# Banded and neighbourhood attention: one fp32 product with the values, replaced by three fp32r products of split operands

### What does this kernel compute?

```python
# windowed: 8 query heads, 2 key/value heads, head size 64, per block of 128 queries
m = (jnp.abs(kj - qi) <= WINDOW) & (pos_k >= 0) & (pos_k < S)      # three blocks of keys
m = jnp.concatenate([m, ctx_mask], axis=1)                         # and all 256 context keys
m_ = jnp.maximum(jnp.max(s, axis=-1, keepdims=True), sk)
e = jnp.exp(s - m_)
p = e / (jnp.sum(e, axis=-1, keepdims=True) + jnp.exp(sk - m_))
out = jnp.einsum('bhgqk,bkhd->bqhgd', p, v)

# neighbourhood: 8 heads, head size 64, grid 16 x 64; 8 rows x 16 columns of keys, with a bias, and the context
s = jnp.einsum('bqhd,bkhd->bhqk', q, k) * (q.shape[-1] ** -0.5) + bias[None]
p = jax.nn.softmax(jnp.where(mask, s, -jnp.inf), axis=-1)
out = jnp.einsum('bhqk,bkhd->bqhd', p, v)
```

### Which lines change?

The flag `split` of `attend`, true only for the latent stage, becomes `three` and now governs only how the scores are made. The split of exponentials and values, three products, a second exponential on ScalarE, a subtraction on DVE for each step, and a LAG of 3 in place of 2, hold for all three stages.

```diff
-    split = parts == "three"
-    PT, LAG = 4, 3 if split else 2
+    three = parts == "three"
+    PT, LAG = 4, 3
...
-        if split:
-            vh, vl = sb("vh", [P, 2, NT, v_width + 1], F32R), sb("vl", [P, 2, NT, v_width + 1], F32R)
-            ph, pl = sb("ph", [P, PT, BANK], F32R), sb("pl", [P, PT, BANK], F32R)
+        vh, vl = sb("vh", [P, 2, NT, v_width + 1], F32R), sb("vl", [P, 2, NT, v_width + 1], F32R)
+        ph, pl = sb("ph", [P, PT, BANK], F32R), sb("pl", [P, PT, BANK], F32R)
...
-                    if split:
-                        pe.wait_ge(s.lo, nth(i, x))
-                        if x % NS == 0:
-                            pe.wait_ge(s.vl, i * 2 + p + 1)
-                    else:
-                        pe.wait_ge(s.ex, nth(i, x))
+                    pe.wait_ge(s.lo, nth(i, x))
+                    if x % NS == 0:
+                        pe.wait_ge(s.vl, i * 2 + p + 1)
...
-                    prods = ((vh, ph), (vl, ph), (vh, pl)) if split else ((v_sb, pt_sb),)
+                    prods = ((vh, ph), (vl, ph), (vh, pl))
...
-                    if split:
-                        nc.scalar.activation(pt_sb[:, x % PT, 0:t.n * P], scores(x)[:, 0:t.n * P], ACT.Exp).then_inc(s.pf, 1)
-                        nc.scalar.activation(ph[:, x % PT, 0:t.n * P], scores(x)[:, 0:t.n * P], ACT.Exp).then_inc(s.ex, 1)
-                    else:
-                        nc.scalar.activation(pt_sb[:, x % PT, 0:t.n * P], scores(x)[:, 0:t.n * P], ACT.Exp).then_inc(s.ex, 1)
+                    nc.scalar.activation(pt_sb[:, x % PT, 0:t.n * P], scores(x)[:, 0:t.n * P], ACT.Exp).then_inc(s.pf, 1)
+                    nc.scalar.activation(ph[:, x % PT, 0:t.n * P], scores(x)[:, 0:t.n * P], ACT.Exp).then_inc(s.ex, 1)
...
-                        if split and x % NS == 0:
+                        if x % NS == 0:
                             values_high(i, x // NS)
...
-                        if split and not (first and x == 0):
+                        if not (first and x == 0):
                             low_part(i - 1 if x == 0 else i, x - 1)
-                        if split and x % NS == 1:
+                        if x % NS == 1:
                             values_low(i, x // NS)
```

More of the change, by code:

```diff
@@ L1349, in sb @@
             return st.enter_context(nc.sbuf_tensor(f"{name}_{nm}", shape, dt))
-        D = MLA_QK if split else HD
-        if split:
+        D = MLA_QK if three else HD
+        if three:
             q_sb, k_sb = sb("q", [D + 1, 2, 2, TOK], F32R), sb("k", [D + 1, 2, 2, TOK], F32R)
@@ L1444, in fetch @@
                         wait_then_store(sp, s.pv, (i - 1) * V + (p + 1) * NS, s.mk)
-                    more = (None, None) if split else (q_top[0:D, p], k_top[0:D, p])
+                    more = (None, None) if three else (q_top[0:D, p], k_top[0:D, p])
                     load_head(sp, i, p, (q_sb[:, p], k_sb[:, p], v_sb[:, p, :, 0:v_width], *more), s.ld0 if p == 0 else s.ld1, s.lf0 if p == 0 else s.lf1)
@@ L1487, in rough @@
                         more = [m for m in rough_added(p, piece) if c <= m[0] < c + n]
-                        r = D if split else 2 * D
+                        r = D if three else 2 * D
                         mm = pe.matmul(rough_scores()[:, c:c + n], q_sb[0:r, p, 0, piece.q * P:(piece.q + 1) * P],
@@ L1507, in score @@
                     out = scores(x)[:, 0:t.n * P]
-                    prods = ((1, 0), (0, 1)) if split else ((0, 0),)
-                    r = D if split else 2 * D
+                    prods = ((1, 0), (0, 1)) if three else ((0, 0),)
+                    r = D if three else 2 * D
                     if x % NS == 0:
@@ L1577, in _ @@
             def _(act):
-                if split:
-                    act.wait_ge(s.vone, 1)
+                act.wait_ge(s.vone, 1)
                 def extreme_row(i, b, free):
@@ L1738, in _ @@
                 walk(dve, PAIRS, pair)
-                if split:
-                    low_part(PAIRS - 1, V - 1)
+                low_part(PAIRS - 1, V - 1)
                 for b in after(LAG + 1):
```

### What did one profiled run look like?

The page is one execution under the profiler, slowest core; times in us unless marked ns, Lnnn a source line. Parts: engine busy times, 40 slices in busy tenths (PEclk is TensorE's granted clock), DMA queues, the critical chain, the costliest instruction groups (busy, mean ns, idle before and its releaser), DMA issues. The chain is left out here.

```text
span 3952.5 us, 47916 instructions
## 1 busy us (share of the span) xinstructions
PE 3590.1 (91%) x17932; PEld 2879.1 (73%) x17932; DVE 2003.9 (51%) x2906; ACT 1296.8 (33%) x2312; POOL 171.2 (4%) x186
## 2 busy tenths in 40 slices
PE   8687889696899999999997979699799889999999
PEld 2476766586788888888885858577577688888887
DVE  2474355586664444434454445588654373333333
ACT  2353234465441111111114535466433351111111
POOL 0210020000120000000001100000000020000000
PEclk9898989898999999999998989799899999999999
DMA  8345464441332222212213344422444331111112
GB/s 309 102 150 174 127 134 97 98 107 59 94 89 65 65 69 60 60 54 68 68 43 133 133 160 136 120 67 58 95 90 106 97 104 46 45 49 48 50 53 69
DMA packets 439684, 370.72 MB, mean 94 GB/s; under 512 B 103509, under 2 KB 382437, under 8 KB 434405
## 3 DMA queue, kind: packets, MB, share of 16 engines
q1 hardware_dynamic: 439525, 368.61, 32.8%
HBM read 280.86 MB, written 87.69 MB: 93 GB/s over the span
## 5 line engine op out<-in xcount | busy, mean ns | idle before, releaser
L2036 DVE SCALAR_TENSOR_TENSOR xT<-ps,mods,xT 128x1024 f32<-128x1024 f32 x192 | 189.4, 1014 | 424.0 <-PE ps L2250 424.0
L2250 PE MATMUL ps<-e_gh,e_w2h 128*128 128x512 f32 x1280 | 356.8, 377 | 5.9 <-DVE e_w2l L2492 3.6
L2250 PE MATMUL ps<-e_gl,e_w2h 128*128 128x512 f32 x1280 | 352.8, 373 | 0.0
L2250 PE MATMUL ps<-e_gh,e_w2l 128*128 128x512 f32 x1280 | 352.3, 373 | 0.0
L2542 DVE TENSOR_TENSOR e_plain<-e_plain 128x1280 f32<-128x1280 f32 (+1 forms) x64 | 86.9, 1358 | 479.6 <-ACT e_plain L2407 479.6
L2250 PE MATMUL ps<-e_hl,e_w1h 128*128 128x512 f32 (+1 forms) x1200 | 327.2, 370 | 0.0
L2250 PE MATMUL ps<-e_hh,e_w1l 128*128 128x512 f32 (+1 forms) x1200 | 327.2, 370 | 0.0
L2250 PE MATMUL ps<-e_hh,e_w1h 128*128 128x512 f32 (+1 forms) x1200 | 327.1, 370 | 0.0
L2407 ACT ACTIVATE e_plain<-ps 128x1280 f32<-128x1280 f32 (+1 forms) x64 | 72.7, 1135 | 758.5 <-PE ps L2250 757.0
L2250 PEld LDWEIGHTS ps<-e_gh,e_w2h 128*128 128x128 f32 x1280 | 225.0, 190 | 55.3 <-DVE e_gl L2546 8.0
L2250 PEld LDWEIGHTS ps<-e_gh,e_w2l 128*128 128x128 f32 x1280 | 226.3, 190 | 43.5
(11 more groups left out here) (349 smaller groups left out, 7458.8 us busy)
## 6 DMA issues: line engine op xcount, KB each, us to landing
e_raw<-in_mlp_w SPq DMA_DIRECT2D x64, 512.0 KB, 4.2
e_raw<-in_mlp_w SPq DMA_DIRECT2D x128, 256.0 KB, 3.0
aw<-in_ada_w SPq DMA_DIRECT2D x12, 2048.0 KB, 8.2
e_raw<-in_w_out SPq DMA_DIRECT2D x48, 512.0 KB, 3.8
rstd<-in_ada_w SPq DMA_DIRECT2D x64, 384.0 KB, 3.4
qkC<-pc_stage SPq DMA_DIRECT2D x72, 192.0 KB, 2.7
hT<-pa_hb SPq DMA_DIRECT2D x10, 1024.0 KB, 5.4
qkA<-pa_stage SPq DMA_DIRECT2D x20, 512.0 KB, 3.2
```

The source lines that it names most:

```text
L2036: ins = k.nc.vector.scalar_tensor_tensor(out=x, in0=ps, scalar=k.mods[:, layer, gate, bass.ds(n, 1), w], in1=x, op0=ALU.mult, op1=ALU.add)
L2250: mm = pe.matmul(k.ps[:, SB * (e % 2) + b, 0:n], w[:, e % 2, f], m[:, f, c0:c0 + n], start=(f == 0 and x == 0), stop=(f == nf - 1 and x == 2))
```

### What were the times without the change?

| | |
|---|---|
| median of 3 runs | 3950.14 us (3949.11 to 3957.3) |
| profiled execution | 3954.3 us, span 3952.5 us |
| PE busy | 3590.1 us, 91% |
| DVE busy | 2003.9 us, 51% |
| ACT busy | 1296.8 us, 33% |
| first to last exponential of `ab` | 510.3 to 699.2 us |
| first to last exponential of `ac` | 2551.5 to 2825.9 us |
| first to last exponential of `ad` | 2862.0 to 3098.7 us |

### Faster or slower?

About level: a run takes 0.22% less time than it did.

The kernel after takes 3944.0 us (median of 11 runs, 3942.3 to 3949.6), the kernel before 3957.3 us over 11 runs beside it (3943.9 to 3959.0). The ratio is 0.9978 with a 95% interval of 0.9968 to 0.9987: faster by 0.22%, which is 8.7 us of 3957. The ratio goes with the means of the runs, which are 8.9 us apart; the medians are 13.3 apart, since single executions of the kernel before spread over 15 us. The profiled execution of after took 3944.0 us.

The account below looks back on a forecast made before the run. TensorE was taken to set the pace in both stages before, DVE in the banded stage after. Banded 15 us slower and neighbourhood about 13 us faster made about +2 us: 3953 us, range 3930 to 3980.

Parts of the forecast that it names:

- within 0.2%: Whole kernel: the forecast case of a time within 0.2% of the kernel before, chance 0.34.
- TensorE's saving: Banded and neighbourhood stages: 0.19 us less per step of 512 columns, about 15 and 19 us.
- DVE takes over: Banded stage: DVE needs 188 us, more than TensorE's 170, and idles in six of sixteen steps; 15 us slower.
- ScalarE has room: Both changed stages: the second exponential added on ScalarE fits its spare time; no size given.

### Why was the prediction wrong?

**The two changed stages came out near the forecast, in sum.** The prediction said that the banded stage would be 15 us slower and the neighbourhood stage 13 us faster, sum +2. The traces gave +18.8 and -16.0 between first and last exponential, sum +2.8. Both parts missed by 3 to 4 us, and that the misses cancel in the sum is luck.

**The step that failed was the silent one: that nothing else moves.** The sum added two stages and took all other code as fixed. But the latent projection (from its first load of a tile to its last), 1500 us later and unchanged, took 187.3 us after the change against 195.3 and 198.0 in two traces of before, and the hand-over behind the banded stage (from its last exponential to the first of the differential attention) 31.2 against 34.7 and 32.5. These 12 us turn +2.8 into -9.0, and the measured change is -8.7 us (ratio 0.9978, interval 0.9968 to 0.9987). By this sum the kernel would have been within 0.2% without them, on the slow side. They come with the change in the banded stage: with that alone the projection took 187.0 us, with the neighbourhood stage alone changed 197.7.

**The cause of the 9 us in the projection is where TensorE's instruction fetches fall.** The windows view of before over four tiles of the projection shows what TensorE executes (products and loads, then the other engines):

```profile
2375.80:2463.10 87.30, 82.59 (x515) 71.91 (x514) 49.44 (x93) 46.09 (x108) 7.39 (x20) 0.98 0.46 133
```

That is (515 + 514) / 4 = 257 instructions per tile, and one fetch of 16,384 bytes per tile, so the fetch comes at nearly the same point of every tile. An fp32 product leaves two loads and two products in the trace, three fp32r products leave three of each: two instructions more per step, in 32 steps of a pair of heads, in three copies of the loop body, so 2 x 32 x 3 = 192, three quarters of a fetch of 256. In the later tiles of before the fetch fell 12 to 16 us behind the tile's load, as the first stores of the tile's results were issued; after the change it fell 17 to 20 us behind it. The store of the values took 2.7 us to land before, 2.5 in its second trace, and 2.1 after (medians of ten). ScalarE, which refills the buffers that those stores empty, waited for them 17.0 us before and 11.7 us after, 3.4 and 1.7 us at the longest, and TensorE waits for ScalarE. With more waits the granted clock was lower as well, 0.90 and 0.88 in the two traces of before against 0.91, and TensorE's same work took 3 to 5 us more of the 8 to 11. With the kernel before lengthened by 192 TensorE instructions ahead of the banded stage, the projection took 188.0 us, that store 2.1 us, and the kernel ran at 0.9977 of before, though that total is not all explained: the added instructions made the banded part itself 11 to 13 us longer. With the kernel after lengthened by 64 more, one whole fetch in all, the projection took 195.3 us, that store 2.6 us, and the kernel was back at 1.0001 of before. How one fetch makes the stores late was not measured.

The hand-over, 2.4 us of the 12, goes with the fetches too: in the four traces with a projection of 195 us or more (before twice, the neighbourhood stage alone changed, the lengthened kernel after) a fetch of 16,384 bytes starts 9.4 to 10.2 us behind the last exponential of the banded stage, and the hand-over takes 32.5 to 34.7 us. In the other seven there is none in the first 43 us, and it takes 31.1 to 31.6. What waits there was not followed up.

In the Trainium skill, "Runtime: NRT & Kernel Launch", section "Instruction fetch mechanics", an engine refills its instruction memory in blocks of 16 KiB, 256 instructions, over a DMA queue of its own, and the cost of crossing a block is "mostly hidden". The trace agrees on size and cadence (16,384 bytes, one per 257 instructions). On the cost the measurement decides: the place of the fetch in a tile makes 7 to 11 us of difference in this stage, which has one fetch per tile.

**TensorE's saving was right in the neighbourhood stage and too large in the banded one.** The prediction took 0.87 us for the fp32 product at 512 columns and 0.68 for three fp32r ones, and so 19 us less work for TensorE in the neighbourhood stage and 15 in the banded one. In the banded stage TensorE's busy time fell from 179.5 us between first and last exponential to 171.4, by 8 us, and to 169.9 with both new operations cut to 8 columns. Why it is not 15 stays open. In the neighbourhood stage TensorE had been busy 235.2 of 236.7 us, and 218.0 of 220.9 after: 16 of the 19 us arrived, 3 more than forecast. DVE was busy there for 179 of 221 us and did not become the limit.

**In the banded stage the size was nearly right (15 forecast, 19 measured), the reason half right.** The prediction said that DVE takes over with 188 us of work, and that ScalarE has room. The subtractions and splits did take 74 us of DVE, where the prediction had 71. But they overlap a little with the instructions around them (in the rows below the maximum starts at 605.34, the subtraction ahead of it ends at 605.42), and DVE's busy time rose by only 59.5 us, from 117.3 to 176.8 in windows around the stage. Between first and last exponential DVE was busy for 172.6 of 209.3 us, ScalarE for 130. Neither is full; they are in series. For each step TensorE's scores pass through two exponentials and then the subtraction, and DVE, working in order, cannot turn to the next maximum before the second exponential of the step before is there. The timeline of the kernel after shows it:

```profile
603.61 0.60 ACT L1598 ACTIVATE ab_pt<-ps 128x512 f32<-128x512 f32 x1 [0.36 <-PE ps L1520]
...
604.06 0.33 PE L1488 MATMUL ps<-ab_k,ab_q 128*128 128x256 f32 x1
604.11 0.59 ACT L1599 ACTIVATE ab_ph<-ps 128x512 fp32r<-128x512 f32 x1
...
604.73 0.69 DVE L1707 TENSOR_TENSOR ab_pl<-ab_pt,ab_ph 128x512 fp32r<-128x512 f32 x1 [1.59 <-ACT ab_ph L1599]
...
605.34 0.42 DVE L1663 TENSOR_REDUCE ab_top<-ps 128x1 f32<-128x256 f32 x1
605.79 0.21 DVE L1665 TENSOR_SCALAR ab_nm<-ab_top,ab_sinks 128x1 fp32r<-128x1 f32 x1
605.81 0.39 PE L1488 MATMUL ps<-ab_k,ab_q 128*128 128x256 f32 x1 [0.84 <-DVE ab_top L1663]
```

The rough score of 604.06 is done by about 604.4, but DVE first waits 1.59 us for ScalarE, subtracts, and reduces only at 605.34; TensorE then stands for 0.84 us. With the subtraction of the banded stage on 8 columns its stretch fell from 209.3 to 198.0 us, with the second exponential on 8 columns to 200.8, with both to 186.4 (the two gains, 11.3 and 8.5, add up to 19.8 of the 22.9), and with the subtraction merely placed behind the maximum to 205.2, which is not much more than the 3.2 us between two traces of before. So ScalarE's exponential costs nearly as much as DVE's subtraction, and the two together are the main cause of the longer stage. With both nearly gone the stage is still only 2.5 us under the 188.9 of before, although TensorE's busy time is 9.6 us less. Both operations keep a fixed cost at 8 columns (0.16 and 0.17 us), and DVE still waits 37.4 us for that exponential there. The products now also come three steps behind the scores instead of two, which was not tested by itself, and how the rest divides stays open.

### What carries over to other kernels?

An engine with room to spare still lengthens the chain when its new work stands between two others: price the chain per step (scores, two exponentials, subtraction, maximum), not each engine's sum. Changing one stage also moves the code of all that come behind it on that engine; where a loop's length is close to one instruction fetch, as the 257 instructions of a tile are here, a stage that nobody touched can change by 4 to 5%, so compare unchanged stages too before a gain of a few tenths of a per cent is credited to the edit. A difference like that is cheap to test, by lengthening the code with instructions that do nothing of use; look in the trace at what they cost, since they may not be free. Take a second trace before a few microseconds of one stage are believed: here the same kernel gave 188.9 and 192.1 us.

### What did the runs show of the hardware that was not expected?

An instruction fetch of 16,384 bytes, at one point of a 21 us tile or 6 us later, makes the unchanged projection 7 to 11 us longer or shorter (187.0, 187.3 and 188.0 us against 195.3, 195.3, 197.7 and 198.0), although its share of the DMA engines in the 1.5 us around it is only 4 to 6% and, in the tile of the longer case that was read, no data moves beside it. The store of 256 KB issued near that moment took 2.3 to 2.7 us to land (medians of four traces) in place of 2.1 (the other seven).

96 products of 128 columns, put where TensorE had been waiting for 20 us, took 20.4 us, 0.21 us each, at a granted clock of 0.50 (1.2 GHz), after TensorE had been idle for 5.6 us, and so ran past the end of the wait.
